# A gated DeltaNet layer whose keys carry the root of beta, and whose query norm is applied to the output

## The chip, the cores and the metric

The kernel is one program, launched once on all 8 NeuronCores of a Trainium2 chip. The metric is the device time of the slowest core in microseconds (us). Before the change it is 2427.74 us, the median of 3 runs (2427.47 to 2428.72). The cores don't speak to each other: each computes the first layer's token mixer for all 512 tokens for itself. A profile is of one execution, on its slowest core. In all that follows PE is TensorE, DVE is VectorE, ACT is ScalarE, POOL is GpSimd and SP is SyncE; PEld is TensorE's loading of weights.

## What is computed

The reference is a decoder trunk of two layers over 512 tokens and 1024 channels: a gated DeltaNet layer, then latent attention, each followed by an expert network and layer norms. The change lies in the DeltaNet layer alone. It has 8 heads of 128 channels:

```python
q, k, v = split(silu(conv(h @ w_in)))
q = l2_normalize(q);  k = l2_normalize(k)             # x * rsqrt(sum(x*x) + 1e-6), for each token and head
beta = sigmoid(b_logit)
g = -exp(a_log) * softplus(a_logit + dt_bias)
# chunk_gated_delta_rule, for each chunk and head:
q = q * dk ** -0.5
g = cumsum(g)
decay = where(tril, exp(g[:, None] - g[None, :]), 0)
k_beta = k * beta[:, None]
lower = where(strict, (k_beta @ k.T) * decay, 0)
rhs = concatenate([v * beta[:, None], k_beta * exp(g)[:, None]], -1)
u, w = split(triangular_solve(I + lower, rhs))
# the step from chunk to chunk:
v_new = u - w @ state
o = (q * exp(g)[:, None]) @ state + ((q @ k.T) * decay) @ v_new
state = state * exp(g_last) + (k * exp(g_last - g)[:, None]).T @ v_new
# after it:
out = (rms_norm(o, norm_g) * silu(z)) @ w_out
```

The reference cuts the tokens in chunks of 64; the kernel takes chunks of 128, which gives the same numbers.

## The kernel before

The program is a row of stages. Each stage is a block in which every engine has its own list of instructions, and ends at a barrier of all engines (`Stage.__exit__`, L72). Four stages make the DeltaNet layer: `gdnp` projects the input and convolves (29 to 219 us of the profile), `gdnn` normalizes queries and keys and makes the gates (220 to 261), `gdnr` runs the delta rule (262 to 519), and `gdnq` projects out and normalizes (519 to about 590). The expert network `p0`, the attention and the core's own 64 tokens' part of the second layer fill the rest.

**The stage `gdnn`** (`gdn_normalize_gates`, L381). Queries and keys lie as `qkvT`, channels on the 128 partitions and tokens in the row. ScalarE squares the 16 tiles of 128x512 through a ring of four buffers. TensorE sums each over the partitions with a matmul against a matrix that is one in a single column (L445, 8 rows of `total` for the queries, 8 for the keys). After the root (L436) and the reciprocal (L486, one instruction for each half) it spreads each row over 128 partitions (L457, `wide`), and VectorE multiplies the tile with it (L490). Between lies a chain of small VectorE instructions on 128x32 tiles (L470 to L483, each waiting for the one before) that makes beta, g, its sums within a chunk (`sum`), and `last` and `rest` for the decay. A fp32 matmul of the program stands as two in the trace.

**The stage `gdnr`** (`gdn_recur`, L511). The 8 heads go in four pairs (`i`), the two heads of a pair in turn (`j`), and each step does the four chunks (`n`) of a head in one tile of 128x512. The order of steps on each engine is written out by hand, in the three lists `PE_STEPS`, `ACT_STEPS` and `DVE_STEPS`; `Steps.after` turns a step's name into the count of a semaphore that others wait for. The steps of a pair: g is spread (`gB`), and its sum over tokens comes out as a matrix (`row`); `gap` and `dec` make exp(-gap), `decM` its lower half; k and v are copied (`kS`, `vS`); `kk` is k times itself, `knat` and `vnat` are k and v turned, `qk` is k times q. `L` is the system matrix, with beta in its rows. `decM` and `L` are turned by TensorE (`decT`, `LT`) and copied back by ScalarE (`decMT`, `U`), since the upper halves are needed too. `LD`, `UD`, `UO` and `Y0` are cut from them with masks. Then the inverse is built from squarings (`L2` to `W2`): each is 8 matmuls, a copy to SBUF by ScalarE or VectorE, and the next. At last the four chunks follow one another (`v0 s0 o0` to `v3 s3 o3`): ScalarE copies the new v, VectorE updates the state, ScalarE squares the output with a sum (L692) and copies it to `o` (L693), and GpSimd multiplies it with z (L565). At the start of each pair ScalarE waits for all that TensorE and VectorE had to do in the pair before, and then makes `gB`, `kS` and `vS`. In the first pair GpSimd multiplies z with `norm_g` (L557), once its load has landed.

## Time and profile before

| | |
|---|---|
| median of 3 runs | 2427.74 us |
| the profiled execution | 2427.09 us |
| its span on the slowest core (core 0) | 2425.3 us |
| spans of the 8 cores | 2396.7 to 2425.3 us |
| mean granted TensorE clock of core 0 | 0.928 |
| busy share of the span | PE 86%, DVE 65%, ACT 32%, POOL 25% |
| HBM, mean over the span | 199 GB/s |

The span goes from the first instruction to the last one; 1.8 us lie around it. A row of a timeline has the start in us from the span's start, the length in us, the engine, the line of the program, the operation, what it writes and reads, and how many instructions the row merges; in brackets stand the idle time of the engine before it and what ended it. Instructions on ScalarE and VectorE overlap a little at their ends, so a merged row is shorter than the sum of its parts.

### The profile page before, as it was taken

Reading aid. Unit: us, or ns where it says so; the run is one execution under the profiler, and the core shown is the slowest. Engines: PE = TensorE matmul, PEld = TensorE weight load, DVE = VectorE, ACT = ScalarE, POOL = GpSimd, SP = SyncE. Lnnn points to the kernel's source line nnn. Section 1 sums busy time; section 2 is a strip of 40 time slices with the busy share of each in tenths; the row PEclk is TensorE's granted clock in tenths of the full one; section 3 lists DMA queues with packets and bytes.
Section 4 is the critical chain, followed back from the end, with each engine's and each line's share of the span. In section 5 each row is a group of like instructions: output and inputs, shape, how many; then the busy total and the mean of one; then the engine's idle time right before and its main releaser. Section 6 shows DMA issues by size and latency. Waiting matters only on the chain. (4 is left out here: it accounts for less than half of the span.)

```text
span 2425.3 us, 29504 instructions; the slowest of 8 cores (2396.7 to 2425.3 us)
## 1 busy us (share of the span) xinstructions
PE 2096.4 (86%) x10899; PEld 1781.7 (73%) x10899; DVE 1585.0 (65%) x3178; ACT 778.7 (32%) x1285; POOL 598.1 (25%) x404
## 2 busy tenths in 40 slices
PE   6998788877899999889885899999999995986685
PEld 5886588867779988878884788887888884466232
DVE  3540755544587999599974677777687674437854
ACT  2224233332223333456642233333343332310100
POOL 2431100022320222122322233333234321002450
PEclk9999899989999999999997999999999997975798
DMA  4230000012315788588888999999999856127996
GB/s 123 87 94 11 2 1 1 1 54 72 102 62 173 248 252 263 169 277 293 285 306 270 305 313 310 320 306 310 323 311 310 283 202 220 70 87 277 320 336 249
DMA packets 208350, 484.93 MB, mean 200 GB/s; under 512 B 16432, under 2 KB 129552, under 8 KB 198992
## 3 DMA queue, kind: packets, MB, share of 16 engines
q1 hardware_dynamic: 147728, 236.87, 30.5%
q0 software_dynamic: 46224, 201.87, 25.5%
q10 hardware_dynamic: 14256, 44.31, 4.9%
q8 instruction: 87, 1.43, 0.2%
q14 instruction: 55, 0.45, 0.1%
HBM read 437.38 MB, written 45.61 MB: 199 GB/s over the span
## 5 line engine op out<-in xcount | busy, mean ns | idle before, releaser
L2390 PE MATMUL p0e_ops<-p0e_vh,p0e_acth 128*128 128x512 f32 x768 | 241.8, 396 | 39.3 <-DVE p0e_actl L2483 39.3
L1873 POOL DMA_INDIRECT p0e_v_rows<-in_v_dram,p0h_ids x128 | 194.9, 1523 | 300.2 <-DVE trunk_h L1881 254.5
L2390 PE MATMUL p0e_ops<-p0e_vl,p0e_acth 128*128 128x512 f32 x768 | 240.8, 395 | 0.0
L2390 PE MATMUL p0e_ops<-p0e_vh,p0e_actl 128*128 128x512 f32 x768 | 239.9, 394 | 0.0
L2413 ACT CAST p0e_vh<-p0e_v 128x1024 fp32r<-128x1024 f32 x128 | 134.3, 1049 | 212.6 <-DMA p0e_v<-in_v_dram 196.5
L2491 DVE TENSOR_TENSOR p0e_vl<-p0e_v,p0e_vh 128x1024 fp32r<-128x1024 f32 x128 | 156.1, 1219 | 65.1 <-ACT p0e_vh L2413 65.1
L2390 PEld LDWEIGHTS p0e_ops<-p0e_vh,p0e_acth 128*128 128x128 f32 x768 | 145.6, 191 | 69.3 <-DVE p0e_vl L2491 34.2
L1832 PE MATMUL p0s_qps<-p0h_hTh,p0s_high 128*128 128x384 f32 x512 | 175.5, 343 | 15.5 <-DVE p0s_low L2051 15.5
L1832 PE MATMUL p0s_qps<-p0h_hTl,p0s_high 128*128 128x384 f32 x512 | 173.3, 339 | 0.0
L1832 PE MATMUL p0s_qps<-p0h_hTh,p0s_low 128*128 128x384 f32 x512 | 173.3, 339 | 0.0
L2390 PEld LDWEIGHTS p0e_ops<-p0e_vl,p0e_acth 128*128 128x128 f32 x768 | 146.8, 191 | 31.7
L2390 PEld LDWEIGHTS p0e_ops<-p0e_vh,p0e_actl 128*128 128x128 f32 x768 | 146.6, 191 | 31.3
L1881 DVE SCALAR_TENSOR_TENSOR trunk_h<-p0e_v_rows,p0h_weight,trunk_h 128x1024 f32<-128x1024 f32 x128 | 163.6, 1278 | 0.2
L2199 PE MATMUL p0g_bank<-p0g_first,p0g_second 128*128 128x128 f32 x768 | 106.3, 292 | 33.2 <-issue 21.4
L2199 PEld LDWEIGHTS p0g_bank<-p0g_first,p0g_second 128*128 128x128 f32 x768 | 98.9, 203 | 40.0 <-issue 25.8
L1849 POOL DMA_INDIRECT p0g_u_rows<-in_u_dram,p0h_ids x56 | 75.1, 1341 | 202.4 <-DVE p0g_u_rows L1856 151.5
L1832 PEld LDWEIGHTS p0s_qps<-p0h_hTh,p0s_high 128*128 128x128 f32 x512 | 97.0, 189 | 21.1 <-DVE p0s_low L2051 20.7
L211 POOL TENSOR_TENSOR gdnp_low<-gdnp_raw,gdnp_high 128x2048 fp32r<-128x2048 f32 x16 | 73.7, 4609 | 124.5 <-ACT gdnp_high L206 124.5
L1832 PE MATMUL p0e_hps<-p0h_hTh,p0e_uTh 128*128 128x384 f32 x288 | 97.2, 337 | 5.4 <-DVE p0e_uTl L2487 5.4
L2051 DVE TENSOR_TENSOR p0s_low<-p0s_raw,p0s_high 128x1024 fp32r<-128x1024 f32 x64 | 78.3, 1225 | 35.9 <-ACT p0s_high L2006 34.5
L2483 DVE TENSOR_TENSOR p0e_actl<-p0e_ge,p0e_acth 128x384 fp32r<-128x384 f32 x92 | 50.9, 553 | 74.6 <-ACT p0e_acth L2418 73.9
L1735 POOL DMA_INDIRECT ownp_rows<-in_uv_dram,ownp_ids x44 | 52.2, 1186 | 190.2 <-DVEq L1589 160.2
(529 smaller groups left out, 5093.6 us busy)
## 6 DMA issues: line engine op xcount, KB each, us to landing
p0e_v<-in_v_dram SPq DMA_DIRECT2D x128, 512.0 KB
p0s_raw<-in_uT_dram SPq DMA_DIRECT2D x64, 512.0 KB
gates<-p0g_grid ACTq DMA_DIRECT2D x6, 4096.0 KB
p0e_u<-in_uT_dram SPq DMA_DIRECT2D x36, 512.0 KB
p0e_ge<-early SPq DMA_DIRECT2D x92, 192.0 KB
p0e_g_early<-gates SPq DMA_DIRECT2D x46, 384.0 KB
gdnp_raw<-in_a_w_in_dram SPq DMA_DIRECT2D x16, 1024.0 KB
p0g_u<-in_uT_dram SPq DMA_DIRECT2D x28, 512.0 KB
```

Source lines behind the costliest of these rows:

```text
L211: self.nc.gpsimd.tensor_tensor(flat(self.low[n % 2][:]), flat(self.raw[n % 2][:]), flat(self.high[n % 2][:]).bitcast(F32), ALU.subtract).t ...
L1735: self.nc.gpsimd.indirect_dma_start(self.rows[i % self.ring], None, self.uv, bass.IndirectOffsetOnAxis(ap=self.ids[:, i:i + 1], axis=0)).t ...
L1832: return self.nc.tensor.matmul(out, w[:, k, :], x[:, k, 0:DENSE], start=(i == 0), stop=(i == self.steps - 1))
L1849: self.nc.gpsimd.indirect_dma_start(self.rows[i % self.ring][:], None, self.u_tab, bass.IndirectOffsetOnAxis(ap=self.ids[:, at:at + 1], ax ...
L1873: self.nc.gpsimd.indirect_dma_start(self.rows[i % self.RING][:], None, self.v_tab, bass.IndirectOffsetOnAxis(ap=self.ids[:, i:i + 1], axis ...
L1881: self.nc.vector.scalar_tensor_tensor(self.acc, self.rows[i % self.RING][:], self.weight[:, i:i + 1], self.acc, ALU.mult, ALU.add).then_in ...
L2051: nc.vector.tensor_tensor(uTl[n % 2], u[n % RAWS].rearrange("p (k n) -> p k n", n=P), uTh[n % 2].bitcast(F32), ALU.subtract).then_inc(u_lo ...
L2199: last = nc.tensor.matmul(bank[b][:, m, :], second[r][:, m, :], first[r][:, m, :], start=True, stop=True)
L2390: last = nc.tensor.matmul(ops[t][half][:], lhsT[m % ACTS][:, at], rhs[m % VS][:, half * BANK:(half + 1) * BANK], start=(m == 0 and n == 0) ...
L2413: nc.scalar.copy(vh[m % VS][:], v[m % RAW_V][:]).then_inc(v_high, 1)
L2483: nc.vector.tensor_tensor(act_l[m % ACTS][:], product(m)[:], f32(act_h[m % ACTS][:]), ALU.subtract).then_inc(act_low, 1)
L2491: nc.vector.tensor_tensor(vl[m % VS][:], v[m % RAW_V][:], f32(vh[m % VS][:]), ALU.subtract).then_inc(v_low, 1)
```

## The change

The keys are multiplied with the root of beta where they are normalized: the reciprocal is taken of the root of (sum + 1e-6)(1 + exp(-b_logit)), so `qkvT` holds k times the root of beta. With it `kk` times the decay is a symmetric matrix, `M`; both halves of the system are cut from it with masks, and neither it nor the decay is turned. The decay itself is made symmetric, as exp(-|gap|), with the absolute value taken on ScalarE. The unknowns of the triangular system are then scaled with the same root, so `vb` is v times the root of beta (`gate["beta"]` holds the root now). The queries are not normalized: the four chunks' sums of q squared come from 32 matmuls with one column each, and the factor `gate["q"]` multiplies the output and its square, as a pointer operand of the two instructions on ScalarE.

In `gdnr` the copies of the next pair are moved: `next_gB` stands after `wT`, `next_kS` between the last `v` and the last `o`. ScalarE no longer waits for the other engines at a pair's start. The product of z and `norm_g`, with its load, is moved from `gdnr` to `gdnn`. Two tiles that shared buffers with others (`U4`, `NT`) have their own.

```diff
@@ gdn_normalize_gates @@
+                sp.dma_start(grow[:], norm_g.broadcast_to([P, P])).then_inc(load_gain, 16)
+
+            @block.gpsimd
+            def _(pool):
+                pool.wait_ge(load_gain, 16)
+                for n in range(TT):
+                    tile = z[:, n, :].rearrange("p (h d) -> p h d", d=P)
+                    nc.gpsimd.tensor_tensor(tile, tile, grow[:].unsqueeze(1).broadcast_to([P, H, P]), ALU.mult).then_inc(gained, 1)
+                pool.wait_ge(gained, TT)
...
+                nc.scalar.activation(faint[:], logitsT[0:H, :], ACT.Exp, scale=-1.0).then_inc(fainted, 1)
...
-                for n in range(RING, HEADS_QK):
-                    square(n)
-
+                for n in range(H // 2, H):
+                    square_k(n)
+                for n in range(H):
+                    nc.scalar.activation(q_squares[n][:], qkvT[:, n, :], ACT.Square).then_inc(q_squared, 1)
+                act.wait_ge(measured, 1)
+                nc.scalar.activation(factor[0:H, :], factor[0:H, :], ACT.Sqrt).then_inc(k_rooted, 1)
+                act.wait_ge(chain, 5)
+                nc.scalar.activation(gate["beta"][:], gate["beta"][:], ACT.Sqrt).then_inc(beta_rooted, 1)
+                act.wait_ge(q_summed, 1)
+                nc.scalar.activation(gate["q"][:], q_total[:], ACT.Sqrt, bias=eps[:], scale=float(P)).then_inc(q_rooted, 1)
...
-                for n in range(HEADS_QK):
-                    pe.wait_ge(squared, n + 1)
-                    nc.tensor.matmul(total[n // H][:], into[:, n % H, :], sq[n % RING][:], start=(n % H == 0),
-                                     stop=(n % H == H - 1)).then_inc(summed, 1)
-                    if n == H - 1:
-
-                        pe.wait_ge(chain, 9)
-                        nc.tensor.matmul(sums[:, 0, :], c["upper"][:], flat(gate["g"][:]), start=True, stop=True)
-                        nc.tensor.matmul(sums[:, 1, :], c["ones"][:], flat(gate["g"][:]), start=True, stop=True).then_inc(gates_summed, 1)
-                for n in range(HEADS_QK):
-                    pe.wait_ge(inverted, n // H + 1)
+                pe.wait_ge(ready, 4)
+                for n in range(H):
+                    pe.wait_ge(k_squared, n + 1)
+                    last = nc.tensor.matmul(total[:], into[:, n, :], k_squares[n][:], start=(n == 0), stop=(n == H - 1))
+                last.then_inc(k_summed, 1)
+                pe.wait_ge(chain, 9)
+                nc.tensor.matmul(sums[:, 0, :], c["upper"][:], flat(gate["g"][:]), start=True, stop=True)
+                nc.tensor.matmul(sums[:, 1, :], c["ones"][:], flat(gate["g"][:]), start=True, stop=True).then_inc(gates_summed, 1)
+                for n in range(H):
+                    pe.wait_ge(q_squared, n + 1)
+                    for tile in range(TT):
+                        last = nc.tensor.matmul(q_total[:, tile, n:n + 1], q_squares[n][:, tile * P:(tile + 1) * P], c["ones"][:, 0:1],
+                                                start=True, stop=True)
+                last.then_inc(q_summed, 1)
+                pe.wait_ge(k_inverted, 1)
...
+                dve.wait_ge(fainted, 1)
+                nc.vector.tensor_scalar(faint[:], faint[:], 1.0, None, ALU.add).then_inc(raised, 1)
+                dve.wait_ge(raised, 1)
+                dve.wait_ge(k_summed, 1)
+                dve.wait_ge(ready, 4)
+                nc.vector.scalar_tensor_tensor(factor[0:H, :], total[:], RMS_EPS, faint[:], ALU.add, ALU.mult).then_inc(measured, 1)
+                dve.wait_ge(k_rooted, 1)
+                nc.vector.reciprocal(factor[0:H, :], factor[0:H, :]).then_inc(k_inverted, 1)
...
+                    nc.vector.tensor_tensor(qkvT[:, H + n, :], qkvT[:, H + n, :], wide[n % RING][:], ALU.mult).then_inc(scaled, 1)
+                dve.wait_ge(q_rooted, 1)
+                nc.vector.reciprocal(gate["q"][:], gate["q"][:]).then_inc(q_inverted, 1)
...
@@ gdn_recur: orders of the steps @@
-    PE_STEPS = Steps("row kk knat vnat qk decT LT L2 U2 Y1 L4 U4 Y2 L8 Y3 YT N NT W0 N2 N2T W1 N4T W2 wT "
+    PE_STEPS = Steps("row kk knat vnat qk L2 U2 Y1 L4 U4 Y2 L8 Y3 YT N NT W0 N2 N2T W1 N4T W2 wT "
                      + " ".join(f"v{n} s{n} o{n}" for n in range(C)), G)
-    ACT_STEPS = Steps("gB kS vS dec expRow decMT U L2 L4 L8 YT N N2 N4T wT " + " ".join(f"v{n} o{n}" for n in range(C)), G)
-    DVE_STEPS = Steps("gap decM qg kbg kdec vb L0 L attnT LD UD UO Y0 U2 Y1 U4 Y2 Y3 NT W0 N2T W1 W2 "
+    ACT_STEPS = Steps("vS gap decay expRow L2 L4 L8 YT N N2 N4T wT next_gB " + " ".join(f"v{n} o{n}" for n in range(C - 1))
+                      + f" v{C - 1} next_kS o{C - 1}", G)
+    DVE_STEPS = Steps("M LD UD kbg kdec Y0 vb decMT attnT U2 Y1 U4 UO qg Y2 Y3 NT W0 N2T W1 W2 "
...
@@ gdn_recur: TensorE @@
-                    each("row", of("gB"), lambda j, n: c["upper"][:], acts=["gB"])
-                    each("kk", of("kS"), of("kS"), acts=["kS"])
+                    from_before("next_gB", G, G - 1)
+                    each("row", of("gB"), lambda j, n: c["upper"][:])
+                    from_before("next_kS", 2 * G, G - 1)
+                    if i:
+                        from_dve(f"s{C - 1}", G - 1, i - 1)
+                        from_act(f"o{C - 1}", G - 1, i - 1)
+                    each("kk", of("kS"), of("kS"))
                     turn("knat", of("kS"))
                     turn("vnat", of("vS"), acts=["vS"])
                     each("qk", of("kS"), lambda j, n: qkvT[:, bass.ds(i * G + j, 1), n * P:(n + 1) * P],
-                         acts=["expRow"], dves=["gap"])
-                    turn("decT", of("decM"), dves=["L0"])
-                    turn("LT", of("L"), dves=["L", "kdec"])
-                    each("L2", of("UD"), of("LD"), dves=["UD", "vb"])
-                    each("U2", of("LD"), of("UD"), dves=["attnT"])
-                    each("Y1", of("L2"), of("Y0"), acts=["L2", "decMT"], dves=["Y0"])
-                    each("L4", of("U2"), of("L2"), acts=["U"], dves=["U2"])
+                         acts=["expRow"])
+                    each("L2", of("UD"), of("LD"), dves=["M", "LD", "UD"])
+                    each("U2", of("LD"), of("UD"), dves=["kbg", "kdec"])
+                    each("Y1", of("L2"), of("Y0"), acts=["L2"], dves=["Y0", "vb"])
+                    each("L4", of("U2"), of("L2"), dves=["attnT", "U2"])
...
@@ gdn_recur: ScalarE @@
-                    act.wait_ge(pe_done, PE_STEPS.rounds(i))
-                    act.wait_ge(dve_done, DVE_STEPS.rounds(i))
-                    do("gB", lambda j: nc.scalar.copy(b["gB"][j][:], gate["g"][:, :, bass.ds(i * G + j, 1)].broadcast_to([P, C, P])))
-                    for part, step in ((1, "kS"), (2, "vS")):
-                        do(step, lambda j: nc.scalar.copy(b[step][j][:].rearrange("p n t -> p (n t)").unsqueeze(1),
-                                                          qkvT[:, bass.ds(i * G + j + part * H, 1), :]))
-                    do("dec", lambda j: nc.scalar.activation(b["gap"][j][:], b["gap"][j][:], ACT.Exp, scale=-1.0), dves=["gap"])
+                    do("vS", lambda j: nc.scalar.copy(b["vS"][j][:].rearrange("p n t -> p (n t)").unsqueeze(1),
+                                                      qkvT[:, bass.ds(i * G + j + 2 * H, 1), :]))
+
+                    def gaps(j):
+                        for n in range(C):
+                            last = nc.scalar.activation(b["gap"][j][:, n, :], ps("row", j)[:, n, :], ACT.Abs,
+                                                        bias=gate["sum"][:, n, i * G + j:i * G + j + 1], scale=-1.0)
+                        return last
+
+                    do("gap", gaps, pes=["row"])
+                    do("decay", lambda j: nc.scalar.activation(b["gap"][j][:], b["gap"][j][:], ACT.Exp, scale=-1.0), acts=["gap"])
                     do("expRow", lambda j: nc.scalar.activation(b["expRow"][j][:], ps("row", j)[:], ACT.Exp), pes=["row"])
-                    do("decMT", lambda j: nc.scalar.copy(b["decMT"][j][:], ps("decT", j)[:]), pes=["decT"])
-                    do("U", lambda j: nc.scalar.copy(b["U"][j][:], ps("LT", j)[:]), pes=["LT"])
...
+                    if i + 1 < H // G:
+                        do("next_gB", lambda j: spread_g(i + 1, j))
...
+                        if n == C - 1:
+                            if i + 1 < H // G:
+                                do("next_kS", lambda j: move_k(i + 1, j))
...
-                            nc.scalar.activation(squares[j][:], out, ACT.Square, accum_out=square_sums[:, n, head:head + 1])
-                            return nc.scalar.copy(o[:, n, head * P:(head + 1) * P], out)
+                            scale = gate["q"][:, n, head:head + 1]
+                            nc.scalar.activation(squares[j][:], out, ACT.Square, scale=scale, accum_out=square_sums[:, n, head:head + 1])
+                            return nc.scalar.mul(o[:, n, head * P:(head + 1) * P], out, scale)
...
@@ gdn_recur: VectorE @@
-                    def lows(j):
-                        for n in range(C):
-                            last = nc.vector.scalar_tensor_tensor(b["L"][j][:, n, :], ps("kk", j)[:, n, :],
-                                                                  gate["beta"][:, n, bass.ds(i * G + j, 1)],
-                                                                  b["decM"][j][:, n, :], ALU.mult, ALU.mult)
-                        return last
-
-                    do("gap", gaps, pes=["row"])
-                    do("decM", lambda j: tt(b["decM"][j][:], b["gap"][j][:], lower4, ALU.mult), acts=["dec"])
```

VectorE, from the start of a pair to the first squared copies, before (names of buffers without their numbers; `bank` is PSUM, `gdnr_L` is first `L`, `trunk_block` the mask of blocks of 16; x2 is the pair's two heads):

```order
L721 TENSOR_SCALAR gdnr_gap<-gdnr_bank_0,gdn_sum 128x128 x8
L733 TENSOR_TENSOR gdnr_decM<-gdnr_gap,trunk_lower 128x512 x2
L734 TENSOR_TENSOR gdnr_qg<-gdn_in_qkvT,gdnr_expRow 128x512 x2
L737 TENSOR_TENSOR gdnr_kbg<-gdnr_bank_2,gdn_beta_exp 128x512 x2
L738 TENSOR_TENSOR gdnr_kdec<-gdnr_bank_2,gdn_rest 128x512 x2
L739 TENSOR_TENSOR gdnr_vb<-gdnr_bank_3,gdn_beta 128x512 x2
L727 SCALAR_TENSOR_TENSOR gdnr_L<-gdnr_bank_1,gdn_beta,gdnr_decM 128x128 x8
L741 TENSOR_TENSOR gdnr_L<-gdnr_L,trunk_strict 128x512 x2
L742 TENSOR_TENSOR gdnr_attnT<-gdnr_bank_0,gdnr_decMT 128x512 x2
L743 TENSOR_TENSOR gdnr_LD<-gdnr_L,trunk_block 128x512 x2
L744 TENSOR_TENSOR gdnr_UD<-gdnr_U,trunk_block 128x512 x2
L745 TENSOR_TENSOR gdnr_UO<-gdnr_U,gdnr_UD 128x512 x2
```

and now:

```order
L775 TENSOR_TENSOR gdnr_M<-gdnr_bank_1,gdnr_gap 128x512 x2
L776 TENSOR_TENSOR gdnr_LD<-gdnr_M,gdnr_mask_LD 128x512 x2
L777 TENSOR_TENSOR gdnr_UD<-gdnr_M,gdnr_mask_UD 128x512 x2
L778 TENSOR_TENSOR gdnr_kbg<-gdnr_bank_2,gdn_exp 128x512 x2
L779 TENSOR_TENSOR gdnr_kdec<-gdnr_bank_2,gdn_rest 128x512 x2
L780 TENSOR_TENSOR gdnr_Y<-trunk_ident,gdnr_UD 128x512 x2
L781 TENSOR_TENSOR gdnr_vb<-gdnr_bank_3,gdn_beta 128x512 x2
L782 TENSOR_TENSOR gdnr_decMT<-gdnr_gap,trunk_upper 128x512 x2
L783 TENSOR_TENSOR gdnr_attnT<-gdnr_bank_0,gdnr_decMT 128x512 x2
L784 COPY gdnr_U<-gdnr_bank_2 128x512 x2
L785 TENSOR_TENSOR gdnr_Y<-gdnr_Y,gdnr_bank_3 128x512 x2
L786 COPY gdnr_U<-gdnr_bank_1 128x512 x2
```

`LD` and `UD` come third to sixth instead of after the two turns, and nine pairs of instructions stand ahead of the copy of `U2` (L784); `UO` and `qg` follow behind these rows.

ScalarE, from the last new v of a pair to the next pair's decay, before:

```order
L688 COPY gdnr_vnew<-gdnr_bank_2 128x128 x2
L692 ACTIVATE gdnr_squares,gdn_square_sums<-gdnr_bank_0 128x128
L693 COPY gdn_o<-gdnr_bank_0 128x128
L692 ACTIVATE gdnr_squares,gdn_square_sums<-gdnr_bank_0 128x128
L693 COPY gdn_o<-gdnr_bank_0 128x128
L671 COPY gdnr_gB<-gdn_g 128x512 x2
L673 COPY gdnr_kS<-gdn_in_qkvT 128x512 x2
L673 COPY gdnr_vS<-gdn_in_qkvT 128x512 x2
L675 ACTIVATE gdnr_gap<-gdnr_gap 128x512 x2
```

and now:

```order
L732 COPY gdnr_vnew<-gdnr_bank_0 128x128 x2
L683 COPY gdnr_kS<-gdn_in_qkvT 128x512 x2
L743 ACTIVATE gdnr_squares,gdn_square_sums<-gdnr_bank_2,gdn_q 128x128
L744 ACTIVATE gdn_o<-gdnr_bank_2,gdn_q 128x128
L743 ACTIVATE gdnr_squares,gdn_square_sums<-gdnr_bank_2,gdn_q 128x128
L744 ACTIVATE gdn_o<-gdnr_bank_2,gdn_q 128x128
L706 COPY gdnr_vS<-gdn_in_qkvT 128x512 x2
L711 ACTIVATE gdnr_gap<-gdnr_bank_0,gdn_sum 128x128 x8
```

Only `vS` is left between the last output and the gap; the gap is now made here, in eight instructions, and the two of L744 were copies (L693).

TensorE in `gdnn`, now:

```order
L461 MATMUL gdnn_total<-gdnn_k_squares,gdnn_into 8x512 x8
L464 MATMUL gdnn_sums<-gdn_g,trunk_upper 128x32
L465 MATMUL gdnn_sums<-gdn_g,trunk_ones 128x32
L469 MATMUL gdnn_q_total<-trunk_ones,gdnn_q_squares 128x1 x32
L477 MATMUL gdnn_wide<-gdnn_factor,gdnn_out_of 128x512 x8
```

Before, there were 8 more of the first kind in place of the 32, and 16 of the last kind.

## Rows read from the trace of the kernel before

**Rows 1.** Span and mean granted TensorE clock of the slowest core.

```profile
core 0: 2425.3 us, clock 0.928
```

**Rows 2.** Stretches: length, busy us of PE, PEld, DVE, ACT, POOL; clock, DMA share.

```profile
220.00:261.00 41.00, 33.07 (x68) 10.12 (x68) 21.52 (x37) 17.13 (x29) 0.00 (x0) 0.88 0.00 0
...
262.00:331.30 69.30, 56.32 (x432) 53.60 (x432) 40.40 (x66) 24.16 (x63) 13.24 (x11) 0.88 0.01 2
331.30:395.70 64.40, 56.47 (x451) 53.66 (x452) 34.93 (x70) 25.65 (x68) 4.10 (x10) 0.95 0.00 1
```

**Rows 3.** Waits in 262 to 520 us: total us, times, longest.

```profile
ACT gdnr_decMT L677 <- PE gdnr_bank L597: 33.9, 8, 13.0
...
PEld gdnr_bank L597 <- DVE gdnr_L L727: 22.0, 8, 9.5
```

**Rows 4.** Timeline of the stage gdnn.

```profile
222.45 9.85 PE L445 MATMUL gdnn_total<-gdnn_sq,gdnn_into 128*8 128x512 f32 x16 [3.23 <-DVE gdnn_into L467]
...
224.12 0.21 ACT L421 ACTIVATE gdn_beta<-gdn_in_logits 128x32 f32<-128x32 f32 x1
...
225.76 0.32 ACT L425 ACTIVATE gdnn_e<-gdnn_e,trunk_ones 128x32 f32<-128x32 f32 x1
...
232.44 0.30 PEld L451 LDWEIGHTS gdnn_sums<-gdn_g,trunk_ones 128*128 128x128 f32 x2
...
232.79 7.03 PE L445 MATMUL gdnn_total<-gdnn_sq,gdnn_into 128*8 128x512 f32 x16
...
240.93 6.55 DVE L486 RECIPROCAL gdnn_factor<-gdnn_factor 8x512 f32<-8x512 f32 x2 [7.31 <-ACT gdnn_factor L436]
...
244.32 15.70 PE L457 MATMUL gdnn_wide<-gdnn_factor,gdnn_out_of 128*128 128x512 f32 x32 [4.50 <-DVE gdnn_factor L486]
...
260.06 0.69 DVE L490 TENSOR_TENSOR gdn_in_qkvT<-gdn_in_qkvT,gdnn_wide 128x512 f32<-128x512 f32 x1 [0.17 <-PE gdnn_wide L457]
```

**Rows 5.** Timeline of gdnr, first pair, to the start of L4.

```profile
262.13 1.14 ACT L671 COPY gdnr_gB<-gdn_g 128x512 f32<-128x512 f32 x2 [20.73 <-PEq L55]
...
262.80 3.42 PE L587 MATMUL gdnr_bank<-trunk_upper,gdnr_gB 128*128 128x128 f32 x16 [2.77 <-ACT gdnr_gB L671]
...
264.85 10.18 POOL L557 TENSOR_TENSOR gdn_z<-gdn_z,gdnr_grow 128x1024 f32<-128x1024 f32 x4 [63.13 <-DMA gdnr_grow<-in_a_norm_g_dram]
...
266.25 1.13 DVE L721 TENSOR_SCALAR gdnr_gap<-gdnr_bank,gdn_sum 128x128 f32<-128x128 f32 x4 [0.22 <-PE gdnr_bank L587]
...
267.32 5.51 DVE L733 TENSOR_TENSOR gdnr_decM<-gdnr_gap,trunk_lower 128x512 f32<-128x512 f32 x2
...
272.75 3.42 DVE L734 TENSOR_TENSOR gdnr_qg<-gdn_in_qkvT,gdnr_expRow 128x512 f32<-128x512 f32 x2
...
293.30 0.94 PE L587 MATMUL gdnr_bank<-gdnr_L,gdnr_U 128*128 128x128 f32 x7
```

**Rows 6.** Timeline of gdnr, second pair, to the start of L4.

```profile
331.31 1.14 ACT L671 COPY gdnr_gB<-gdn_g 128x512 f32<-128x512 f32 x2
...
331.99 2.05 PE L587 MATMUL gdnr_bank<-trunk_upper,gdnr_gB 128*128 128x128 f32 x16 [1.26 <-ACT gdnr_gB L671]
...
335.26 1.47 DVE L733 TENSOR_TENSOR gdnr_decM<-gdnr_gap,trunk_lower 128x512 f32<-128x512 f32 x2
...
337.85 1.28 DVE L737 TENSOR_TENSOR gdnr_kbg<-gdnr_bank,gdn_beta_exp 128x512 f32<-128x512 f32 x2
...
339.05 1.28 DVE L738 TENSOR_TENSOR gdnr_kdec<-gdnr_bank,gdn_rest 128x512 f32<-128x512 f32 x2
...
354.81 1.39 PE L587 MATMUL gdnr_bank<-gdnr_L,gdnr_U 128*128 128x128 f32 x11
```

**Rows 7.** Timeline of gdnr: ScalarE among the chunks at a pair's end.

```profile
328.24 0.26 ACT L693 COPY gdn_o<-gdnr_bank 128x128 f32<-128x128 f32 x1
...
328.58 0.27 ACT L688 COPY gdnr_vnew<-gdnr_bank 128x128 f32<-128x128 f32 x1
...
382.57 0.43 ACT L688 COPY gdnr_vnew<-gdnr_bank 128x128 f32<-128x128 f32 x2
```

156 lines of the change are left out of this document (80 added, 76 removed).

## The prediction

> **What bounds the kernel now.** I read the spans first [rows 1]: core 0 ends last, the others up to 28.6 us earlier (the spans in the table). All cores do the DeltaNet layer in full, so what is saved there is saved on each, and core 0 stays the last. Then the busy time of stretches [rows 2]: in the stages the change touches, the DMA engines do nothing (share 0.00 to 0.01), so no load for a later stage is under way, and each stage starts only behind a barrier. A microsecond saved in 220 to 519 us is therefore a microsecond of the span. The waits [rows 3] and the timelines [rows 4 to 7] say what bounds inside: one chain that passes from engine to engine. At the head of a pair VectorE is the late one: TensorE waits for its `L` (22.0 us in 8 waits), and ScalarE for TensorE's turned `decM` (33.9 us in 8). Later in the pair a squaring's matmuls are the bound, with copies hidden behind the other head.
>
> The terms are taken in two stages: `gdnn`, and the heads of the four pairs up to the matmul `L4`, from where the order is as before.
>
> **The stage gdnn.** Before, it ends with the last product at 260.06 + 0.69 = 260.75 [rows 4]. The new chain, on the same clock:
> - The key sums are 16 instructions. The first 16 took 9.85 from 222.45 [rows 4], so they end at 232.3. Squares, the extra Exp (`faint`) and its add lie beside them.
> - The chain up to g: the last of its inputs, the Ln, ends at 226.1 [rows 4]; `faint` adds about 0.6 ahead of it and six small VectorE instructions 1.5, so 228.3 if nothing holds them. But the product of z and `norm_g` now runs on GpSimd here: 10.18 for four [rows 5]. In `gdnr` it began, behind its load, 2.7 after the stage's first copy [rows 5]; as its load is now the third of a stage that begins at 220, I let it run from 224.2 to 234.4. In the first pair it held VectorE: `decM` x2 took 5.51 and `qg` x2 3.42, where the second pair's `decM` took 1.47 [rows 5, 6]. That is 4.0 more for the first two, and about 2 for one of the others: three held instructions, each for most of one of GpSimd's 2.5. Bounds for g: 228.3 (none held) and 235.0 (held until GpSimd is through). I take 235.0, since the held rows read only SBUF, as all six do here.
> - The two sums of g are four instructions. TensorE's pairs of loads come 0.21 apart (x2 in 0.30) [rows 4], so 0.105 each: 235.5.
> - The 32 one-column matmuls are 64 instructions, bound by the same load of 128 columns: 64 x 0.105 = 6.7, to 242.2. The root and reciprocal of the keys (3.3, half of the 6.55 of [rows 4]) end at about 240 and lie beside them.
> - `wide` is 16 instructions instead of 32. Those 32 took 15.70, the first of them slowly; 16 instructions of 512 columns at the high clock took 7.03 [rows 4], and the last product adds 0.7: 249.9.
>
> That saves 10.9. TensorE idles for 2.7 ahead of the sums; in the first pair `row`, after 2.77 idle, took 3.42, mostly at the 1.2 GHz level, and 2.05 at 2.4 GHz in the second pair [rows 5, 6]. I charge 1.4 for that: **9.5 saved**. The ends: 13.4 (none held: then the key sums are the bound, at 232.3) and about -1 (all 64 at the low level, +6.7, and the first seven of `wide` slow, +3).
>
> **The head of a pair.** Before, from ScalarE's first copy to `L4`: 354.81 - 331.31 = 23.5 in the second pair, 293.30 - 262.13 = 31.2 in the first, which carries the holds by GpSimd and the slow `row` [rows 5, 6]. Now, in pairs 1 to 3, from the moment ScalarE ended the last output before:
> - `next_kS` ahead of the last outputs costs 0.1, since they wait for TensorE anyway. The two instructions of an output now have a pointer operand. The nearest rows for its price are the Ln, which has one, 0.32, and the Exp of the same 128x32 without, 0.21 [rows 4]: 0.11 each, four times, 0.44.
> - `vS`: 1.1, as the two copies of L671 [rows 6].
> - `gap`: no row shows Abs. Copies of 128x128 come 0.16 apart (x2 in 0.43) [rows 7]; with a pointer 0.27. Bounds for eight: 1.3 and 2.4 (0.30 each, no overlap). I take 2.2. One decay behind it: 0.6.
> - VectorE then runs without a pause: `M LD UD kbg kdec Y0 vb decMT attnT`, nine pairs at 1.20 (339.05 - 337.85) [rows 6], 10.8, then one copy of `U2`, 0.7. The matmuls between (`L2`, `U2`, `Y1`) fit in its shadow.
>
> Sum 15.9 (0.1 + 0.4 + 1.1 + 2.2 + 0.6 + 10.8 + 0.7); **7.6 saved**. Behind `L4` three costs come: VectorE does `UO` and `qg` (2.4) ahead of `Y2`, where it had been idle, 0.3 late; `next_gB` stands ahead of the first `v` copy, 1.1 [rows 6, 7] (not in the last pair); and the pointer operands on outputs 0 to 2 delay the next `v` copy, since ScalarE ended an output at 328.50 and began the copy at 328.58 [rows 7], so it has no slack: 3 x 0.37 = 1.1. Net 5.1 for pairs 1 and 2, 6.2 for pair 3.
>
> Pair 0 makes all its copies as before, but the first four no longer wait. `row` at the low level ends about 4.9 after the start, gap and decay follow by 6.7, VectorE's 11.5 bring `L4` to 18.2: 13.0 saved, of which about 6 are the three holds. Less 0.3, 1.1 and 1.1: 10.5. The last outputs of all add 0.4. Recurrence: 10.5 + 2 x 5.1 + 6.2 - 0.4 = **26.5 saved**.
>
> **Sum.** 9.5 + 26.5 = 36.0 off the profiled execution's 2427.09 (span 2425.3 and 1.8 around it) gives 2391.1; the median of the runs is 0.65 higher, so 2391.7. I say 2391.5.
>
> **A rule weighed against the trace.** The three held instructions of the first pair each have two inputs in SBUF [rows 5]. The Trainium skill (SBUF — State Buffer, Who interferes with whom) says that VectorE loses a shared port to GpSimd for a whole instruction if it has two SBUF inputs or runs in a two-port mode, which the tensor-scalar form can enter. That speaks against moving the product into `gdnn`, whose small chain has both kinds. By the rule with both kinds, g comes at 235.0, as taken; by its first kind alone, at 232.3, and the stage saves 13 instead of 9.5.
>
> **The rivals.**
> - A, everything I charged is hidden. `gap` in the first pair read PSUM beside GpSimd's product and took 1.13 for four, as elsewhere [rows 5]; so perhaps the small instructions aren't held (+4 saved), and a pointer operand costs nothing (0.8 + 1.5 per pair, four times: +9). 2378.
> - B, `gdnn` gives nothing: its one-column matmuls find TensorE at the low level and keep it there. For it: the stage's first matmuls and `wide` each ran slowly after an idle stretch [rows 4]; against: 64 loads in a row leave no gaps. 2401.
> - C, in the new head TensorE works in bursts with gaps of 0.5 to 1.9 us between `L2`, `U2`, `Y1` and `L4`, and goes on from `L4` at 1.2 GHz for two more steps: 2 x 1.8 for each pair, 14 in all. Against: the second pair's mean clock is 0.95 with one gap of 3.3 [rows 2, 3]. 2406.
> - D, slower: the same gaps hold TensorE at the low level through the whole squaring, from `L2` to `wT`. These are 18 steps of 1.8, so +32 for each pair, 128 in all, and 2391.5 + 128 = 2520. It decides against the change once more than 36/128 = 28% of these steps run low. Against it, the same clock of 0.95.
> - E, no change: the time saved comes back later, as waits on HBM. The stretches without DMA [rows 2] speak against it: nothing runs ahead that could be late. 2427.
>
> **How the numbers follow.** Forecast 0.45, with its own range 2385 to 2398; A 0.18; B 0.15; C 0.15; D 0.04; E 0.03. The range, 2374 to 2407, holds the forecast, A, B and C. About 0.2% (5 us) can be told from no change. Faster by more: the forecast, A, B and C, 0.93. Within: E, 0.03. Slower: D, 0.04.
>
> **What would show each step.** In `gdnn`, the VectorE chain's instructions 2 us long beside GpSimd's, and the 64 one-column instructions in 6.7 us; that block ends near 250. In the pair heads, `M` to `attnT` in one row without idle time, and `L4` 16 us behind `vS`'s start less 0.5; Abs near 0.37 each. ScalarE, not TensorE, ahead of `v1` to `v3`. No wait of TensorE on a turned tile. It is wrong if the granted clock of the pairs falls below 0.9, if Abs brings loads of tables into the pairs, or if the stages behind 519 us lengthen.

## The result and the profile after

Six runs each of both kernels gave a ratio of 0.9877 (95% interval 0.9839 to 0.9915) to the kernel before. The changed kernel took 2402.9, 2403.2 and 2406.2 us where the kernel before has 2427.74, some 24 us less (0.990 of it, inside that interval). The forecast was 2391.5, with a range of 2374 to 2407: the sign and the range held, the size was some 12 us too good. (Executions in which a die was held at a lower clock are left out, here and below; in the profiled one it was the die of cores 0 to 3, so it is read on core 7, against core 7 of the kernel before.)

The span and mean granted clock of core 7 in the changed kernel:

```profile
core 7: 2371.7 us, clock 0.935
```

Stretches of core 7: length, busy us of PE, PEld, DVE, ACT and POOL with their instructions, granted clock, DMA share, GB/s. The changed kernel (the stage `gdnn`, the recurrence `gdnr`, the row of 64 one-column matmuls in `gdnn`, all that comes behind the recurrence):

```profile
215.80:255.10 39.30, 31.42 (x100) 19.14 (x100) 19.84 (x29) 16.39 (x32) 9.29 (x4) 0.74 0.01 2
255.10:481.10 226.00, 201.94 (x1664) 192.14 (x1664) 117.80 (x204) 94.27 (x265) 14.53 (x32) 0.99 0.00 1
230.20:244.00 13.80, 13.80 (x66) 13.80 (x67) 4.35 (x5) 0.75 (x3) 0.00 (x0) 0.50 0.01 1
481.10:2371.70 1890.60, 1648.38 (x8082) 1398.05 (x8082) 1342.03 (x2770) 611.87 (x937) 514.45 (x338) 0.93 0.75 246
```

The kernel before, on its core 7 (the same three stages; core 0 of it is in [rows 1, 2]):

```profile
218.20:258.70 40.50, 31.83 (x68) 10.07 (x68) 21.54 (x37) 17.07 (x30) 0.00 (x0) 0.92 0.00 0
258.70:512.70 254.00, 216.40 (x1728) 205.00 (x1728) 142.45 (x264) 92.38 (x250) 24.93 (x36) 0.94 0.01 1
512.70:2399.10 1886.40, 1642.60 (x8082) 1395.31 (x8082) 1341.91 (x2770) 610.85 (x937) 503.61 (x338) 0.93 0.75 247
```

So `gdnn` gave 1.2 us of the 9.5 that were forecast, and the recurrence 28.0, where 26.5 were forecast. What comes behind was 4.2 longer. The mean clock tells where to look: 0.99 in the recurrence (0.94 before), but 0.74 in `gdnn` (0.92 before), and 0.50, which is the 1.2 GHz level, through the whole row of 64. The timeline of `gdnn` in the changed kernel, core 7:

```profile
217.24 4.89 PE L461 MATMUL gdnn_total<-gdnn_k_squares,gdnn_into 128*8 128x512 f32 x8 [2.69 <-DVE gdnn_into L486]
...
220.07 9.29 POOL L419 TENSOR_TENSOR gdn_z<-gdn_z,gdnn_grow 128x1024 f32<-128x1024 f32 x4 [23.02 <-DMA gdnn_grow<-in_a_norm_g_dram]
...
222.51 3.60 PE L461 MATMUL gdnn_total<-gdnn_k_squares,gdnn_into 128*8 128x512 f32 x8 [0.38 <-ACT gdnn_k_squares L425]
222.87 1.90 DVE L495 TENSOR_SCALAR gdnn_x<-gdnn_x 128x32 f32<-128x32 f32 x1
...
224.81 2.30 DVE L496 TENSOR_TENSOR gdnn_x<-gdnn_x,gdnn_e 128x32 f32<-128x32 f32 x1
...
227.14 2.27 DVE L497 TENSOR_TENSOR gdnn_x<-gdnn_x,gdnn_arow 128x32 f32<-128x32 f32 x1
...
229.44 0.18 DVE L498 TENSOR_SCALAR gdn_g<-gdnn_x 128x32 f32<-128x32 f32 x1
...
229.68 0.41 PE L464 MATMUL gdnn_sums<-gdn_g,trunk_upper 128*128 128x32 f32 x2 [3.56 <-DVE gdn_g L498]
...
230.17 13.79 PE L469 MATMUL gdnn_q_total<-trunk_ones,gdnn_q_squares 128*128 128x1 f32 x64
...
231.48 3.34 DVE L506 RECIPROCAL gdnn_factor<-gdnn_factor 8x512 f32<-8x512 f32 x1 [0.70 <-ACT gdnn_factor L443]
...
243.82 8.78 PE L477 MATMUL gdnn_wide<-gdnn_factor,gdnn_out_of 128*128 128x512 f32 x16
...
252.64 0.69 DVE L514 TENSOR_TENSOR gdn_in_qkvT<-gdn_in_qkvT,gdnn_wide 128x512 f32<-128x512 f32 x1 [0.17 <-PE gdnn_wide L477]
```

The rows that answer to these are [rows 4]. VectorE's small instructions take 1.90, 2.30 and 2.27 us beside GpSimd's product and 0.18 behind it. TensorE idles 3.56 until `g`, and then the row of 64 takes 13.79 us instead of 6.7 (in the wait the granted clock is still near 1.00, 0.98 from 228.0 to 230.2; it is 0.50 from the row's begin), while the keys' reciprocal (L506, ended 234.8) waits for it with its result for 9 us. The broadcasts begin slowly for the same reason: 8.78 for 16.

The head of the second pair, changed kernel, core 7:

```profile
312.72 0.38 ACT L744 ACTIVATE gdn_o<-gdnr_bank,gdn_q 128x128 f32<-128x128 f32 x1
313.12 1.14 ACT L706 COPY gdnr_vS<-gdn_in_qkvT 128x512 f32<-128x512 f32 x2
...
314.17 2.17 ACT L711 ACTIVATE gdnr_gap<-gdnr_bank,gdn_sum 128x128 f32<-128x128 f32 x8
...
316.97 1.29 DVE L775 TENSOR_TENSOR gdnr_M<-gdnr_bank,gdnr_gap 128x512 f32<-128x512 f32 x2 [4.36 <-ACT gdnr_gap L716]
...
318.17 1.28 DVE L776 TENSOR_TENSOR gdnr_LD<-gdnr_M,gdnr_mask_LD 128x512 f32<-128x512 f32 x2
...
327.77 1.29 DVE L784 COPY gdnr_U<-gdnr_bank 128x512 f32<-128x512 f32 x2
...
328.60 2.02 PE L609 MATMUL gdnr_bank<-gdnr_L,gdnr_U 128*128 128x128 f32 x16 [1.57 <-DVE gdnr_U L784]
```

Compare [rows 6]. From the end of the last output (313.10) to `L4` (328.60) are 15.5 us. TensorE no longer waits for a turned tile; VectorE runs `M` to the copy of `U2` in one row of pairs 1.20 apart, and TensorE waits for its last copy.

On the mean of the eight cores the stages read as follows. `gdnn` is counted from its first DMA (of `a_log`) to the first copy of `gdnr`, and `gdnr` from there to the memset of `gdnq_rms_eps`. The third column of numbers is what both stages are shorter than before, by the first profile of before; the last is by how much the mean span over the cores and over the runs is shorter than that of the kernel before on the same chip.

| kernel | gdnn | gdnr | both, less than before | mean span, less than before |
|---|---|---|---|---|
| before (two profiles) | 41.2, 41.1 | 255.4, 255.3 | | |
| changed (two profiles) | 39.6, 39.9 | 226.4, 226.2 | 30.6, 30.5 | 26.6, 27.2 |
| query sums first | 33.8 | 226.4 | 36.4 | 32.3 |
| GpSimd's product behind g | 32.8 | 226.4 | 37.4 | 33.3 |
| GpSimd's product back in gdnr | 32.2 | 230.9 | 33.5 | 29.5 |
| product behind g, 128 columns | 27.7 | 226.4 | 42.5 | 39.5 |
| 128 columns alone | 33.8 | 226.1 | 36.7 | 32.0 |
| next_gB behind v0's copy | 40.1 | 223.6 | 32.9 | 28.3 (one run) |
| no copies ahead | 40.6 | 229.5 | 26.5 | 26.8 (one run) |
| product behind g, 128 columns, next_gB later | 27.8 | 223.3 | 45.5 | 41.8 |

This table is the ruler for what follows: from core to core the time behind `gdnr` varies by 26 us within one execution (1882.6 to 1908.5 before), so a few microseconds of a stage are told by the stage, not by the slowest core.

### The profile page after: what moved, and what is told of

Same layout as the page of the kernel before. It is cut to its first block and busy times, and to the rows that moved or that the text cites. A ratio compares the mean times of both kernels' runs of the same rounds, so it can differ in the third digit from the quotient of the medians.

```text
span 2471.5 us, 29380 instructions; the slowest of 8 cores (2371.7 to 2471.5 us)
## 1 busy us (share of the span) xinstructions
PE 2170.5 (88%) x10867; PEld 1871.6 (76%) x10867; DVE 1558.5 (63%) x3110; ACT 779.1 (32%) x1302; POOL 596.3 (24%) x404
## 5 line engine op out<-in xcount | busy, mean ns | idle before, releaser
L1873 PE MATMUL p0s_qps<-p0h_hTh,p0s_high 128*128 128x384 f32 x512 | 184.7, 361 | 10.5 <-DVE p0s_low L2092 10.4
L1873 PE MATMUL p0s_qps<-p0h_hTh,p0s_low 128*128 128x384 f32 x512 | 183.2, 358 | 0.0
L1873 PE MATMUL p0s_qps<-p0h_hTl,p0s_high 128*128 128x384 f32 x512 | 183.1, 358 | 0.0
L2240 PE MATMUL p0g_bank<-p0g_first,p0g_second 128*128 128x128 f32 x768 | 105.3, 290 | 32.8 <-issue 21.5
L2240 PEld LDWEIGHTS p0g_bank<-p0g_first,p0g_second 128*128 128x128 f32 x768 | 97.7, 200 | 39.6 <-issue 25.4
L1873 PEld LDWEIGHTS p0s_qps<-p0h_hTh,p0s_high 128*128 128x128 f32 x512 | 106.7, 208 | 14.5 <-DVE p0s_low L2092 14.2
L1873 PEld LDWEIGHTS p0s_qps<-p0h_hTl,p0s_high 128*128 128x128 f32 x512 | 106.8, 209 | 0.0
L1873 PEld LDWEIGHTS p0s_qps<-p0h_hTh,p0s_low 128*128 128x128 f32 x512 | 106.7, 208 | 0.0
## 6 DMA issues: line engine op xcount, KB each, us to landing
p0e_v<-in_v_dram SPq DMA_DIRECT2D x128, 512.0 KB, 13.4
p0e_g_early<-gates SPq DMA_DIRECT2D x46, 384.0 KB, 15.4
```

What stands on the lines that cost most here:

```text
L1873: return self.nc.tensor.matmul(out, w[:, k, :], x[:, k, 0:DENSE], start=(i == 0), stop=(i == self.steps - 1))
L2240: last = nc.tensor.matmul(bank[b][:, m, :], second[r][:, m, :], first[r][:, m, :], start=True, stop=True)
```

## The experiments

Two theories stood against each other on `gdnn`. In the first, the forecast's sum holds and what failed was only that `g` came late, so that TensorE idled ahead of the row. In the second, a row of one-column matmuls takes TensorE down by itself, whatever stands ahead of it. On the recurrence the questions were what the copies ahead and the operands of one value per partition cost.

From here on a length of the row of 64 is counted from its first start to its last start; the timeline's row also has the last instruction in it and is about 0.3 us longer. The 13.79 above are 13.4 on this count, and the forecast's 6.7 stands against them.

### The changed kernel again

No edit. 

> The changed kernel once more, beside the kernels below. On an undisturbed core the stage gdnn should last 39.3 us (40.5 in the kernel before) and gdnr 226.0 (254.0 before), and the time should be 0.985 to 0.991 of the kernel before. The 64 one-column instructions should take 13.8 us, at the 1.2 GHz level. Both theories below are about these 13.8: I had forecast 6.7.

Measured: ratio 0.9876 (0.9836 to 0.9917), 2394.8 to 2401.8 us. `gdnn` 37.4 to 41.3 us on the eight cores, and the row of 64 took 12.2 to 13.4. The small gain of `gdnn` is no accident of one execution. On these cores TensorE idled 1.7 to 5.4 us just ahead of the two sums of g and the row, and the clock fell to 0.50 between 3.8 us ahead of the row's begin and 1.4 us behind it. The profile above has one core in which TensorE did not idle there, core 6, where the key sums still ran when `g` came: its row began at 1.00 and took 9.3 us, and its `gdnn` 36.2.

### The queries' sums ahead of the gates' sums

```diff
-                pe.wait_ge(chain, 9)
-                nc.tensor.matmul(sums[:, 0, :], c["upper"][:], ...)
-                nc.tensor.matmul(sums[:, 1, :], c["ones"][:], ...)
                 for n in range(H):
                     pe.wait_ge(q_squared, n + 1)
                     ...
                 last.then_inc(q_summed, 1)
+                pe.wait_ge(chain, 9)
+                nc.tensor.matmul(sums[:, 0, :], c["upper"][:], ...)
+                nc.tensor.matmul(sums[:, 1, :], c["ones"][:], ...)
```

> TensorE does the 32 one-column matmuls right behind the sums of the keys, ahead of the sums of g, so that it does not stand idle for 3.6 us before them. Theory 1 (the idle time makes them slow: TensorE falls to 1.2 GHz while it waits for g, and the matmuls only go on at that level): they take 6.7 to 7.5 us, end near 233, the reciprocal of the keys bounds the spreading, and gdnn lasts 28.5 us instead of 39.3; the time falls by 11 us against the changed kernel. Theory 2 (one-column matmuls bring TensorE down by themselves, whatever ran before): they start at the high level but take 10 us or more, and gdnn lasts 32 to 36 us.

Measured: ratio 0.9884 (0.9845 to 0.9923), 2394.1 to 2399.0 us, `gdnn` 33.8 us on the mean. The row of 64 now follows the key sums without the wait for `g`. It took 8.7 to 11.3 us, starting at the high level and ending at the low one (on core 1 the clock was 0.72 over it). So the wait was part of the loss, and not all: even where TensorE was busy just ahead, the row doesn't run in 6.7. The total doesn't tell this kernel from the changed one (0.9876); the stage does, by 5.8 us.

### GpSimd's product behind g

```diff
                 pool.wait_ge(load_gain, 16)
+                pool.wait_ge(chain, 9)
```

> GpSimd's product of z and the gain waits until g is made; the order on TensorE is that of the changed kernel. The small VectorE instructions are then not held (0.2 us each instead of 1.9 to 2.3), g is there 5.7 us earlier, ahead of the end of the key sums, and TensorE has no idle stretch before the one-column matmuls. Theory 1: these take 6.7 to 7.5 us, gdnn lasts about 27.5 us. Theory 2: they take 10 us or more, gdnn lasts 31 to 35 us. If the holds were of no account at all (the chain to g bounded by something else), gdnn stays at 39 us.

Measured: 2392.6 and 2394.6 us; `gdnn` 32.8 us, 6.8 less. No small instruction is held any more, TensorE goes from the key sums straight on. The row of 64 took 9.0 to 11.7 us. Its stretches on core 5 (columns as above), at its begin, past its middle and behind that:

```profile
231.20:233.20 2.00, 2.00 (x21) 2.00 (x20) 0.45 (x1) 1.98 (x5) 2.00 (x1) 1.00 0.00 0
235.20:237.20 2.00, 2.00 (x16) 2.00 (x16) 2.00 (x1) 0.00 (x0) 2.00 (x2) 0.74 0.03 8
237.20:239.20 2.00, 2.00 (x11) 2.00 (x11) 1.48 (x4) 0.00 (x0) 0.68 (x1) 0.50 0.00 0
```

and its rows in the timeline:

```profile
231.27 9.34 PE L470 MATMUL gdnn_q_total<-trunk_ones,gdnn_q_squares 128*128 128x1 f32 x64
240.47 10.06 PE L478 MATMUL gdnn_wide<-gdnn_factor,gdnn_out_of 128*128 128x512 f32 x16
```

The number in brackets behind PE counts what ran in 2 us, with what only reaches into it: 21 instructions at the high level, then 16, then 11 at the low one. PE and PEld are busy in all of each stretch, and the clock goes from 1.00 to 0.50. From start to start the instructions of this row are 0.112 us apart while the clock is 1.00 and 0.213 after it fell. All 64 at the high level would be 7.1 us, where the forecast's 0.105 gave 6.7: its price was 0.4 too low, and the rest of its error is the level.

### GpSimd's product back in the recurrence

```diff
-                (in gdnn) for n in range(TT): nc.gpsimd.tensor_tensor(tile, tile, grow..., ALU.mult)
+                (in gdnr) the same, ahead of the gating of the outputs
```

> The product of z and the gain, with its load, is back in gdnr, all else as changed. gdnn: as in the run with the late product (27.5 us by theory 1, 31 to 35 by theory 2). gdnr: in the first pair GpSimd's four instructions hold VectorE at LD and UD, whose two inputs lie in SBUF, and not at M, which reads PSUM: two or three holds of about 2 us, so gdnr lasts 230 to 232 us instead of 226.0. If an input in PSUM does not protect, M is held as well and gdnr lasts 233 or more.

Measured: 2395.3 and 2398.7 us; `gdnn` 32.2, `gdnr` 230.9, 4.5 more than the changed kernel's. The first pair of `gdnr` on core 1:

```profile
255.77 9.74 POOL L571 TENSOR_TENSOR gdn_z<-gdn_z,gdnr_grow 128x1024 f32<-128x1024 f32 x4 [53.75 <-DMA gdnr_grow<-in_a_norm_g_dram]
...
259.60 0.69 DVE L774 TENSOR_TENSOR gdnr_M<-gdnr_bank,gdnr_gap 128x512 f32<-128x512 f32 x1 [5.48 <-PE gdnr_bank L608]
...
260.66 0.69 DVE L774 TENSOR_TENSOR gdnr_M<-gdnr_bank,gdnr_gap 128x512 f32<-128x512 f32 x1 [0.37 <-PE gdnr_bank L608]
...
261.26 4.80 DVE L775 TENSOR_TENSOR gdnr_LD<-gdnr_M,gdnr_mask_LD 128x512 f32<-128x512 f32 x2
```

`M` reads PSUM and SBUF and takes its 0.69; `LD` reads two tiles in SBUF, and its pair takes 4.80 where it takes 1.28 elsewhere. Of these two, the one with an input in PSUM is not held and the one with both in SBUF is. The Trainium skill (SBUF — State Buffer, Who interferes with whom) says the same: two SBUF inputs, or a two-port mode that the tensor-scalar form can enter. The trace of `gdnn` agrees for both kinds: L495, a tensor-scalar with its one input in SBUF, was held for 1.90. Here `LD`'s pair costs 3.5 of the 4.5 us. So the change's move of the product into `gdnn` cost more there (7.4) than it saved in `gdnr` (4.5). Out of `gdnn` altogether, the product saves that stage 7.4 us, and 6.8 of these come also from standing behind `g`, where it costs `gdnr` nothing.

### 128 columns for each of the queries' sums

The row's loads stay as they are, and each matmul moves 128 columns of ones instead of one. Results land in overlapping columns, in an order in which the later ones overwrite only what isn't read (of each matmul's 128 results the next one overwrites 127, not 31 of 32 as the expectation has it). Against the run with the product behind `g`, only this differs.

```diff
-        q_total = s.ps("q_total", [P, TT, H])
+        q_total = s.ps("q_total", [P, BANK])
...
+                pool.wait_ge(chain, 9)
...
-                        last = nc.tensor.matmul(q_total[:, tile, n:n + 1], q_squares[n][:, ...], c["ones"][:, 0:1],
+                        at = n * TT + tile
+                        last = nc.tensor.matmul(q_total[:, at:at + P], q_squares[n][:, ...], c["ones"][:],
...
-                nc.scalar.activation(gate["q"][:], q_total[:], ACT.Sqrt, ...)
+                nc.scalar.activation(gate["q"][:], q_total[:, 0:H * TT].rearrange("p (h t) -> p t h", t=TT), ACT.Sqrt, ...)
```

> GpSimd's product waits for the gates' g, and each of the 64 one-column matmuls of the queries' sums has 128 columns instead (31 of 32 results written by one are overwritten by the next, what is read is the same). Theory (matmuls of one column bring TensorE's clock down while they run, those of 128 do not): the 64 take 64 x 0.126 = 8.1 us at a granted clock of 1.00 (the 16 of 128 columns in the recurrence took 2.02 us), where one column took 9.3 to 9.9 us at 0.69 to 0.72 with TensorE busy just ahead; the 16 broadcasts behind them then run high from the first, 0.43 us each, and the stage takes 29.5 us where it took 32.5. Rival (the clock falls there whatever stands in the row, since the stage's work is thin): the 64 take over 11 us at 0.7, and the stage 33 us or more.

Measured: ratio 0.9849 (0.9785 to 0.9913), 2390.9 to 2407.8 us, `gdnn` 27.7, which is 5.1 less than with one column. The timeline on core 5:

```profile
229.07 7.39 PE L471 MATMUL gdnn_q_total<-trunk_ones,gdnn_q_squares 128*128 128x128 f32 x64
...
236.30 7.03 PE L479 MATMUL gdnn_wide<-gdnn_factor,gdnn_out_of 128*128 128x512 f32 x16
...
243.37 0.69 DVE L516 TENSOR_TENSOR gdn_in_qkvT<-gdn_in_qkvT,gdnn_wide 128x512 f32<-128x512 f32 x1 [0.17 <-PE gdnn_wide L479]
```

and the stretch of that row:

```profile
229.10:236.20 7.10, 7.10 (x66) 7.10 (x66) 3.81 (x4) 3.67 (x7) 6.61 (x3) 1.00 0.01 2
```

128 times the columns, and the row is shorter: 7.1 us on each of the eight cores, at a granted clock of 1.00, where one column took 9.0 to 11.7. The instructions are 0.112 us apart, as those of one column at that level. The broadcasts behind it take 7.03, as in the forecast, where they took 9.4 on the mean behind the row of one column. So 2.7 of the 5.1 us come from the row and 2.4 from the broadcasts. The rival (the clock falls there whatever stands in the row) is out. The stage came out 1.8 us below the 29.5 expected, 1.0 of it in the row (7.1 where 8.1 was expected).

The same 128 columns in the changed kernel, with the product where it was, and `g` late:

```diff
(as above, without the line pool.wait_ge(chain, 9))
```

> The changed kernel with 128 columns in each of the 64 matmuls of the queries' sums, and nothing else: GpSimd's product still comes first, so g is late and TensorE idles 3.4 us ahead of the row. Theory (one column in each is what brings the clock down, the idle time only decides how early): the 64 take 7.1 us, a granted clock of 1.00, and the stage 31.5 to 32.5 us, 7 below the changed kernel's 39.3. Rival (the idle time ahead brings it down, and 128 columns helped only where there was none): a clock near 0.5 and 13 us for the 64 of 128 columns, and the stage 39 us.

Measured: ratio 0.9853 (0.9819 to 0.9887), 2399.9 to 2411.0 us; `gdnn` 33.8 on the mean, 31.7 to 36.1. This lies between the two. On two of the eight cores the row ran high from its begin, in 7.1 us; there TensorE's idle time lay earlier, with key sums behind it. On the other six it idled just ahead, and the clock was at 0.50 at the row's begin or fell to it within 0.7 us, and came back up on the way: 8.7 to 9.9. Core 1, which idled 5.20 us ahead of it:

```profile
235.00:237.00 2.00, 0.00 (x0) 0.00 (x0) 1.97 (x2) 0.79 (x1) 2.00 (x2) 0.86 0.00 0
238.40:240.00 1.60, 1.60 (x9) 1.60 (x9) 0.91 (x2) 0.75 (x2) 0.00 (x0) 0.50 0.00 0
242.00:244.00 2.00, 2.00 (x15) 2.00 (x14) 1.20 (x4) 0.00 (x0) 0.00 (x0) 0.69 0.00 0
244.00:246.00 2.00, 2.00 (x21) 2.00 (x20) 0.00 (x0) 0.00 (x0) 0.00 (x0) 1.00 0.03 8
```

In the first stretch TensorE is idle, and the clock falls; the row begins at 0.50 and is back at 1.00 before it ends. In the changed kernel, with one column each, it was at 0.50 over the whole row. So each theory holds a part: just behind idle time the clock is low at or near the row's begin, whatever the columns; with 128 columns it comes back on the way, with one it did not. The expectation, that the idle time only decides how early the clock falls, was too simple. Of the 6.1 us by which this stage is longer than with the product behind `g`, 4.7 are the later begin of the row (15.6 after the stage's, on the mean of the cores, against 10.9) and 1.5 its slower course (8.6 on the mean, against 7.1).

### Outputs without the factor

```diff
-  nc.scalar.activation(squares[j][:], out, ACT.Square, scale=scale, accum_out=...)
-  return nc.scalar.mul(o[:, n, ...], out, scale)
+  nc.scalar.activation(squares[j][:], out, ACT.Square, accum_out=...)
+  return nc.scalar.copy(o[:, n, ...], out)
```

> Leaves out the factor of the query's norm on the outputs (the output is not divided by it), so that ScalarE's two instructions for an output have no operand of one value per partition. Theory of the prediction (these operands cost 0.10 us each and delay what stands behind the outputs): the second output of a pair ends 0.4 us earlier and the copy of v1 0.4 us earlier, in four pairs, so the recurrence takes 2.8 to 3.2 us less than 225.8. The prediction's own figure for three copies of v in each pair would make it 6. Rival (ScalarE has slack there, TensorE's chain sets the steps): no change.

Measured in one run of 2505.7 us, on cores 2, 3, 6 and 7, whose clock was 0.98 to 0.99 in this stage (0.81 on the others): `gdnr` 223.2 to 224.3, 2.7 us less. ScalarE's timeline from the first copy of v to the second output of the first pair, core 7:

```profile
311.94 0.28 ACT L743 ACTIVATE gdnr_squares<-gdnr_bank 128x128 f32<-128x128 f32 x1 [0.86 <-PE gdnr_bank L672]
...
312.75 0.57 ACT L732 COPY gdnr_vnew<-gdnr_bank 128x128 f32<-128x128 f32 x2
314.34 0.28 ACT L743 ACTIVATE gdnr_squares<-gdnr_bank 128x128 f32<-128x128 f32 x1 [1.02 <-PE gdnr_bank L672]
```

From output to output 2.40 us. The same steps in the changed kernel and in the one before:

```profile
301.13 1.13 ACT L680 COPY gdnr_gB<-gdn_g 128x512 f32<-128x512 f32 x2
302.15 0.44 ACT L732 COPY gdnr_vnew<-gdnr_bank 128x128 f32<-128x128 f32 x2
303.45 0.37 ACT L743 ACTIVATE gdnr_squares<-gdnr_bank,gdn_q 128x128 f32<-128x128 f32 x1 [0.86 <-PE gdnr_bank L672]
...
304.65 0.45 ACT L732 COPY gdnr_vnew<-gdnr_bank 128x128 f32<-128x128 f32 x2
306.19 0.37 ACT L743 ACTIVATE gdnr_squares<-gdnr_bank,gdn_q 128x128 f32<-128x128 f32 x1 [1.08 <-PE gdnr_bank L672]
```

```profile
316.36 0.43 ACT L688 COPY gdnr_vnew<-gdnr_bank 128x128 f32<-128x128 f32 x2
317.64 0.28 ACT L692 ACTIVATE gdnr_squares<-gdnr_bank 128x128 f32<-128x128 f32 x1 [0.85 <-PE gdnr_bank L647]
...
320.05 0.28 ACT L692 ACTIVATE gdnr_squares<-gdnr_bank 128x128 f32<-128x128 f32 x1 [1.02 <-PE gdnr_bank L647]
```

2.74 us with the factor, 2.41 before. But from the second output to the third it is 2.79 in the changed kernel (306.19 to 308.98) and 2.78 before (320.05 to 322.83): there the step is not ScalarE's. So of the copies of v the operands delay that of `v1` alone, and with four instructions 0.1 longer each they put off the pair's end by 0.4: (0.33 + 0.4) x 4 = 2.9, where 2.7 were measured. The forecast had charged three copies.

### The next pair's g behind the first copy of v

```diff
-                    do("next_gB", lambda j: spread_g(i + 1, j))
                     for n in range(C):
                         do(f"v{n}", ...)
+                        if n == 0:
+                            do("next_gB", lambda j: spread_g(i + 1, j))
```

> The spread of the next pair's g on ScalarE stands behind the first copy of v instead of ahead of it. Theory (it delays that copy by its 1.1 us and the chain of the recurrence with it): 3 pairs x 1.0 = 3 us less in the recurrence, 222.8 where it takes 225.8. Rival (it runs while TensorE still works on the product that the copy waits for, so it costs nothing): 225.8 as before, and what was ahead of the copy now delays the first output.

Measured in one run, of 2417.0 us: `gdnr` 223.6, 2.8 less. ScalarE in the first pair, core 7:

```profile
305.59 0.43 ACT L727 COPY gdnr_vnew<-gdnr_bank 128x128 f32<-128x128 f32 x2
305.89 1.16 ACT L680 COPY gdnr_gB<-gdn_g 128x512 f32<-128x512 f32 x2
306.93 0.39 ACT L744 ACTIVATE gdnr_squares<-gdnr_bank,gdn_q 128x128 f32<-128x128 f32 x1
```

The copy of v now starts 0.50 after the copy of `wT` (305.09), where it was 1.52 behind it in the changed kernel (300.63 to 302.15), and the first output follows without a wait, 0.98 earlier. Three pairs, 3 x 1.0: as charged, and as expected.

### No copies ahead

```diff
-                    do("next_gB", ...)                    (behind wT)
-                            do("next_kS", ...)            (behind the last copy of v)
+                    do("next_gB", ...); do("next_kS", ...)   (behind the last output)
```

> The next pair's g and k are moved on ScalarE behind the last output of a pair, not ahead. Theory (a prefetch by two copies of each saves what stands between the last output and the row's matmuls, 1.1 + 1.0 us, and gives back the 1.1 us ahead of the first copy of v): each of 3 pair heads 2.1 us longer, each first copy of v 1.1 us earlier, so the recurrence 3 us longer, 229. Rival (prefetch hides nothing, since the row's matmuls wait for other things): 3 us shorter, 222.8.

Measured in one run, of 2404.2 us: `gdnr` 229.5, 3.1 more, as expected. So making these copies ahead brings 3.1 us, even with the 1.0 that each of three `next_gB` costs where it stands.

### All three together

The product behind `g`, 128 columns and `next_gB` behind the first copy of v.

> Three edits together: GpSimd's product waits for g, the queries' sums have 128 columns each, and the spread of the next pair's g stands behind the first copy of v. If the stages' gains add up (27.5 us for the first stage, 223 for the recurrence, where the changed kernel has 39.3 and 226), it is 15 us below the changed kernel, so 2390 us where that has 2404, and a ratio of 0.982 to the kernel before where it has 0.988. If the later stages wait for something else (a core that comes last, a transfer), the stages shorten and the time doesn't: 2400.

Measured: ratio 0.9837 (0.9803 to 0.9871), 2392.2 to 2401.6 us. Its `gdnn` and `gdnr` on core 7:

```profile
219.70:247.20 27.50, 23.52 (x100) 12.01 (x100) 13.71 (x29) 16.35 (x31) 9.49 (x4) 0.94 0.02 4
247.20:470.40 223.20, 202.23 (x1664) 192.27 (x1664) 117.64 (x204) 93.82 (x265) 14.55 (x32) 0.99 0.00 1
```

The changed kernel beside it, on the same chip:

> The changed kernel again beside the other two, to set their times against it on one chip. Expected 2404 us, ratio 0.988 to the kernel before; the first stage 37 to 42 us on the eight cores, the recurrence 225.7 to 227.

Measured: 0.9893 (0.9868 to 0.9917), 2409.6 to 2411.7 us. The middle of four runs is 2395.7 with the edits and 2411.2 without, 15.5 apart, where the two stages' gains add up to 15.0. This version beats both kernels.

### The kernel before, profiled again

> The kernel before, profiled a second time. In every changed kernel the two stages behind the attention layer, the expert selection and the expert gates, together take 694 to 698 us on the mean of the eight cores (421 to 424 and 273 to 275), where the one profile of the kernel before has 690 (419.5 and 270.4). Theory (some of the time saved comes back there, because of what the change does to it): again 689 to 691. Rival (these stages differ by several us from one execution to the next): 693 or more.

The two stages are the expert network's first, which follow the DeltaNet layer. Measured: 693.6 for both together, so the rival's case. Expert selection took 422.9 (419.5 in the first profile), and lies in what the changed kernels have. The expert gates took 270.7 (270.4), and in ten profiles of changed kernels 272.0 to 276.2 (from the first use of `p0g_bank` to the first of `p0e_ops`, on the mean of the cores). Each version but one (a single run) has a mean span 3 to 5 us longer than its stages' gain would make it. Some 3 us of that may lie in the expert gates, which none of the edits touches. It is not shown: in one profile of the kernel before the gates go from 261 to 281 us from core to core, and there are two such profiles. What lengthens the time behind the recurrence stays open.

## Why the prediction was right or wrong, point by point

- **The critical path in the stages**, that a microsecond saved there is one of the span: held nearly. Of 30.6 us saved in the two stages, 27 arrived in the mean span. Where the rest went is open. That core 0 stays the last one did not hold (cores 6, 1 and 1 ended last in the three runs above), and nothing hung on it.
- **gdnn, the time of g.** Set on the first key sum (222.45 in [rows 4], 217.24 here, so 5.21 apart), the forecast had g at 229.8; it came at 229.62. The key sums ended at 226.11, forecast 227.1. Three held instructions were charged and three were held. One of them, L495, has a single input in SBUF, so here the rule of the Trainium skill that the prediction weighed (SBUF — State Buffer, Who interferes with whom) holds in both its kinds; by its first kind alone the forecast had `g` 2.7 earlier. That `g` fits to 0.2 us is in part luck: GpSimd began 1.1 later than the forecast had it (225.3 on its clock, against 224.2) and took 0.9 less (9.29, against 10.18).
- **gdnn, the 32 one-column matmuls: the step that failed.** "64 x 0.105 = 6.7" took the high level for granted once the row had begun, and charged 1.4 for the idle time ahead. The row began at 230.17, forecast 230.3, but took 13.79 us at a clock of 0.50, and left `wide` at 8.78 instead of 7.03. The last product ended at 253.33, forecast 246.1 with the charge: 7.2 of the 8.3 us that are missing on this core. The row's instructions were 0.213 us apart and not 0.105. The other end of the bounds (all 64 low, +6.7, and `wide` slow, +3) was nearly this case; by its own terms that end is 9.5 - 9.7 = -0.2 and not about -1, and `wide` was slow by 1.75 only, so that 1.2 were saved.
- **Rival B** (the row finds TensorE at the low level and keeps it there) gave 2401, at 0.15, and that is what core 7 shows. It is half of the mechanism: with TensorE busy just ahead the row began at 1.00 and came down while it ran, in 8.7 to 11.8 us. What was put against it, that 64 loads in a row leave no gaps, is true and no argument: PE and PEld are busy for all of the 13.80 us, and the clock is 0.50.
- **The head of a pair**: 15.5 us from the last output's end to `L4`. The forecast's sum is 15.9 with 0.5 for the outputs themselves in it, so 15.4 on the same footing. Each of its terms came as sized: eight Abs 2.17 (2.2), `M` 0.8 behind the decay's start (0.6), VectorE's nine pairs 1.20 apart (10.8).
- **Behind L4**: `next_gB` 1.0 in each of three pairs (1.1), the pointer operands once 0.33 instead of three times 0.37. This is the term of the recurrence that was mis-sized, by 0.8 in each pair. It was reasoned from one row, an output that ended at 328.50 and a copy that began at 328.58 [rows 7]; that ScalarE has no slack at one step doesn't say that it has none at the others.
- **The recurrence as a whole**: 28.0 on core 7 and 29.1 on the mean, forecast 26.5. By pairs on core 7 (58.0, 55.8, 55.8 and 56.4 us, where it had 68.0, 61.6, 61.5 and 62.9) the gain is 9.9, 5.8, 5.8 and 6.5; the forecast had 10.5, 5.1, 5.1 and 6.2, less 0.4.
- **Rivals C and D** (the bursts between `L2` and `L4` bring the clock down) fell: 0.99 over the recurrence. **A** fell: the small instructions are held and the operands cost. **E** has only the few microseconds behind the recurrence for it.
- **The size.** 30.6 us in the stages against 36.0 forecast, and 3 to 4 given back behind them. The middle was too low because the likeliest case took its price for a row of one-column matmuls from loads at the high level.

## What to carry to other kernels

Price a row of thin matmuls from a row of the same kind in a trace, its granted clock included: that PE and PEld are busy throughout says nothing of the level. In this row, instructions of 1 and of 128 columns were both 0.112 us apart at the high level, so the columns cost nothing, and they made it shorter. Before work goes to another engine beside a chain, look for what it holds there: GpSimd's product cost 7.4 us at the stage's start, 4.5 in the next stage, and 0.6 behind the value that all wait for.

## What the hardware showed that was not expected

- 64 matmuls of 128 columns took 7.1 us where 64 of one column, with the same weights, took 8.7 to 11.8 with TensorE busy ahead (three kernels, eight cores each) and 12.2 to 13.4 just behind idle time (the changed kernel, profiled again). The granted clock was 1.00 in the first, went from 1.00 to 0.50 in the second, and was at 0.50 from 1.4 us into the row or earlier in the third.
- From the low level, the row of 128 columns came back to 1.00 while it ran (0.50, 0.69, 1.00 in stretches of core 1), the row of one column did not (0.50 over its 13.80 us on core 7).
- An operand of one value per partition lengthened Square of 128x128 from 278 to 368 ns and turned a copy of 258 into an activation of 368. The Trainium skill (ScalarE: Activation LUTs, What ACT_TABLE_LOAD costs) gives about 93 ns for each; the trace agrees for Square, with 90, and shows 110 for the copy that becomes an activation. What such a length costs is another matter: of four copies of v in a pair it delayed one.
